# One transformer kernel on eight cores: the order of weight chunks, gate projections, means and norm sums

## What was changed

- Weight order: the first `w_wo` chunk is loaded ahead of the third late modulation, into the slot that held the second tap chunk (`dg`, 1); the other late modulations and the chunks behind take over the slot of the second late one. The slots of later chunks are renamed to match.
- Attention: in chunk 2 the next scores come ahead of both tap groups; gate projection `sg(0, 1)` stands in chunk 4 behind the convolution's mean, not in chunk 5; in chunk 7 the modulation comes ahead of the variance. ScalarE copies the retention output ahead of one silu.
- Gated branches: the second half's convolution mean is behind the first gate; the second gate of half 0 behind the first branch; VectorE finishes the third late modulation ahead of the retention's norm.
- FFN: the sums of the second half's squares come behind the first `Up` projection; the scaled inputs of that half are made in steps 1 to 3 instead of 0 to 3.

```diff
@@ -22,6 +22,7 @@
 NTAP = (8, 9, 9, 8)
 MODS = [(l, cc) for l in range(DEPTH) for cc in FIRST_MODS + tuple(range(4, 12))]
 FFN_MODS_AT = (12, 15, 19, 23, 27, 31, 35)
+FFN_H1 = {1: (0, 1), 2: (2, 3, 4), 3: (5, 6, 7)}
 H1_AT = (3, 0)
 UNITS = [(s, h, half) for half in range(2) for s in range(2) for h in range(4)]
 LN_KS = math.log(0.125)
@@ -182,17 +183,17 @@
 def _chunk_order():
 
     order = [(('ada', 0, cc), s) for s, cc in enumerate(FIRST_MODS)]
-    turn = (2, 3, 1, 0)
+    turn = (1, 3, 2, 0)
     for l in range(DEPTH):
         late = [('ada', l, cc) for cc in LATE_MODS[l]]
         names = [(('rk', l), 0), (('rq', l), 1)]
         if l == 0:
             names += [(('ada', l, 4), 2), (('ada', l, 5), 3)]
         names += [(('pool', l), 2), (('vv', l), 3), (('conv', l), 0), (('dg', l, 0), 1), (('dg', l, 1), 2), (('gu', l), 3),
-                  (late[0], 0), (late[1], 1), (late[2], 0)]
-        names += [(name, 2) for name in late[3:]]
-        names += [(('wo', l, 0), 1), (('wo', l, 1), 0), (('ffi', l, 0), 2), (('ada', l, 10), 3), (('ffi', l, 1), 3),
-                  (('ffi', l, 2), 1), (('ada', l, 11), 0), (('ffi', l, 3), 0)]
+                  (late[0], 0), (late[1], 1), (('wo', l, 0), 2), (late[2], 0)]
+        names += [(name, 1) for name in late[3:]]
+        names += [(('wo', l, 1), 0), (('ffi', l, 0), 1), (('ada', l, 10), 3), (('ffi', l, 1), 3),
+                  (('ffi', l, 2), 2), (('ada', l, 11), 0), (('ffi', l, 3), 0)]
         if l == 0:
             names.append((('ada', 1, FFN_MODS[0]), turn[0]))
         for jj in range(4, 11):
@@ -200,7 +201,7 @@
                 names.append((('ada', 1, FFN_MODS[jj - 3]), turn[(jj + 1) % 4]))
             names.append((('ffi', l, jj), turn[jj % 4]))
         names += [(('ffo', l, i // 8, i % 8), turn[(i + 3) % 4]) for i in range(16)]
-        order += [(name, (0, 2, 3, 1)[slot] if l else slot) for name, slot in names]
+        order += [(name, (0, 1, 3, 2)[slot] if l else slot) for name, slot in names]
     return order
 
 
@@ -654,14 +655,15 @@
                     pe_sg(e, l, 0, 0)
                 elif c == 5:
                     pe_mod(e, l, late[0])
-                    pe_sg(e, l, 0, 1)
                     pe_o_mean(e, l, 0, 0)
                 elif c == 6:
                     pe_sg(e, l, 1, 1)
                     pe_o_mean(e, l, 1, 0)
+                if c == 2:
+                    pe_scores(e, l, c + 1)
                 if c < 4:
                     pe_taps(e, l, c // 2, c % 2 * 2)
-                if c < 7:
+                if c < 7 and c != 2:
                     pe_scores(e, l, c + 1)
                 if c < 4:
                     pe_taps(e, l, c // 2, c % 2 * 2 + 1)
@@ -669,13 +671,13 @@
                         pe_sg(e, l, 1, 0)
                 elif c == 4:
                     pe_c_mean(e, l, 0)
+                    pe_sg(e, l, 0, 1)
                 elif c == 7:
+                    pe_mod(e, l, late[1])
                     pe_c_var(e, l, 0)
-                    pe_mod(e, l, late[1])
                     pe_o_var(e, l, 0, 0)
                     pe_o_var(e, l, 1, 0)
                 pe_read_out(e, l, c)
-            pe_c_mean(e, l, 1)
 
         def pe_gate(e, l, ti, half):
             pst = duo.take(e, 'gate', l, ti, half)
@@ -700,8 +702,9 @@
             def branch(ti, half):
                 pe_project(e, lambda kt: gu[:, kt, 2 + ti, :], l, 0, half, 'u', l, ti, half)
             pe_gate(e, l, 0, 0)
+            pe_c_mean(e, l, 1)
+            branch(0, 0)
             pe_gate(e, l, 1, 0)
-            branch(0, 0)
             pe_mod(e, l, late[2])
             branch(1, 0)
             pe_gate(e, l, 0, 1)
@@ -752,9 +755,9 @@
                 if j % 2 == 0 and half == 0:
                     e.wait_ge(*w_here(('ffi', l, j // 2)))
                 pe_project(e, lambda kt: wv[:, kt, 0, cols], l, 1, half, 'G', l, j, half, fine=(j == 0))
+                pe_project(e, lambda kt: wv[:, kt, 1, cols], l, 1, half, 'Up', l, j, half, fine=(j == 0))
                 if n == 0:
                     pe_stats(e, l, 1, 1)
-                pe_project(e, lambda kt: wv[:, kt, 1, cols], l, 1, half, 'Up', l, j, half, fine=(j == 0))
                 if n == 6:
                     pe_mod(e, l, 11)
                 elif l == 0 and n in FFN_MODS_AT:
@@ -980,9 +983,9 @@
             act_conv_out(e, l, 1, 0)
             act_conv_out(e, l, 1, 1)
             act_c_bf(e, l, 0)
-            act_sg(e, l, 1, 0)
             act_o_out(e, l, 0, 0)
             act_o_out(e, l, 1, 0)
+            act_sg(e, l, 1, 0)
             act_c_sq(e, l, 0)
             act_c_bf(e, l, 1)
             act_sg(e, l, 0, 1)
@@ -1021,16 +1024,15 @@
 
         def act_ffn(e, l):
             for n, (j, half) in enumerate(FFN_ORDER):
-                if n == 0:
+                if n == 1:
                     act_rs(e, l, 1, 1)
                 e.wait_ge(big.full.sem, big.full.at('G', l, j, half))
                 if n >= 2:
                     e.wait_ge(big.by_dve.sem, big.by_dve.at('Up', l, *FFN_ORDER[n - 2]))
                 e.activation(out=sgt[:, n % 2, :], in_=big.of('G', l, j, half)[:], func=AF.Silu).then_inc(
                     big.by_act.mark('G', l, j, half), 1)
-                if n < 4:
-                    act_shift(e, l, 1, 1, 2 * n)
-                    act_shift(e, l, 1, 1, 2 * n + 1)
+                for kt in FFN_H1.get(n, ()):
+                    act_shift(e, l, 1, 1, kt)
             if l == 0:
                 act_decay(e, 1)
             for kt in range(8):
@@ -1269,15 +1271,15 @@
                     dve_o_mean(e, l, 0, 0)
                     dve_o_mean(e, l, 1, 0)
             dve_mod_fin(e, l, late[1])
+
+        def dve_gated(e, l):
+            dve_gate(e, l, 0, 0)
             dve_c_mean(e, l, 1)
-
-        def dve_gated(e, l):
-            for ti in range(2):
-                dve_gate(e, l, ti, 0)
+            dve_gate(e, l, 1, 0)
             dve_c_norm(e, l, 0)
+            dve_mod_fin(e, l, LATE_MODS[l][2])
             dve_o_norm(e, l, 0)
             dve_u(e, l, 0, 0)
-            dve_mod_fin(e, l, LATE_MODS[l][2])
             dve_u(e, l, 1, 0)
             dve_ret_out(e, l, 0)
             for ti in range(2):
@@ -1315,9 +1317,8 @@
 
         def dve_ffn(e, l):
             for n, (j, half) in enumerate(FFN_ORDER):
-                if n < 4:
-                    dve_scale(e, l, 1, 1, 2 * n)
-                    dve_scale(e, l, 1, 1, 2 * n + 1)
+                for kt in FFN_H1.get(n, ()):
+                    dve_scale(e, l, 1, 1, kt)
                 e.wait_ge(big.full.sem, big.full.at('Up', l, j, half))
                 e.wait_ge(big.by_act.sem, big.by_act.at('G', l, j, half))
                 e.tensor_tensor(out=act[:, j, HS[half]], in0=big.of('Up', l, j, half)[:], in1=sgt[:, n % 2, :], op=ALU.mult).then_inc(
```

## The computation

```
sh1, sc1, ga1, sh2, sc2, ga2 = jnp.split(mod, 6, axis=-1)          # mod = silu(c) @ w_ada[l] + b_ada[l]
h = _rms_norm(x, g_norm1) * (1.0 + sc1) + sh1
proj = h @ w_in
a, uv, p, r = jnp.split(proj, [2 * GROUP_W, 4 * GROUP_W, 5 * GROUP_W], axis=-1)
ya = _conformer_conv(a, conv_dw, conv_b, conv_ln_g, conv_ln_b, conv_pw)   # conv, mean and variance, silu, @ pw
yb = _chunk_gmlp(uv, gmlp_ws, gmlp_b)                                     # u * (ws @ v + b)
yc = _multiscale_pool(p, pool_w, pool_scale)
yd, s_new = _retention(r, ...)                 # two scans over chunks of 128, mean, variance, times silu(g)
x = x + ga1 * (jnp.concatenate([ya, yb, yc, yd], axis=-1) @ w_out)
h = _rms_norm(x, g_norm2) * (1.0 + sc2) + sh2
gt, up = jnp.split(h @ w_ffn_in, 2, axis=-1)
x = x + ga2 * ((jax.nn.silu(gt) * up) @ w_ffn_out)
```

## Where the time went without the edit

| what | us |
|---|---|
| median of 3 runs | 858.09 (857.74 to 858.34) |
| the profiled execution's own time | 860.33 |
| span in that profile, slowest core (core 1) | 858.8 |
| spans, cores 0 to 7 | 849.0, 858.8, 856.2, 847.5, 846.9, 856.0, 847.9, 856.3 |
| TensorE busy, core 1 | 776.2 |
| TensorE idle on the first `w_ada` loads, core 1 | 36.7 |
| wait of the output projection on `w_wo`, cores 0, 1, 3, 4, 5, 7 | 1.7, 4.5, 0.7, 0.5, 2.6, 3.7 |
| TensorE's granted clock, core 1, 172 to 206 us and 206 to 385 us | 0.90 and 1.00 of full |

### Its profile

The page is one execution under the profiler, slowest core; times in us unless marked ns, Lnnn a source line. Parts: engine busy times, 40 slices in busy tenths (PEclk is TensorE's granted clock), DMA queues, the critical chain, the costliest instruction groups (busy, mean ns, idle before and its releaser), DMA issues.

```text
span 858.8 us, 14196 instructions; the slowest of 8 cores (846.9 to 858.8 us)
## 1 busy us (share of the span) xinstructions
PE 776.2 (90%) x5184; PEld 357.9 (42%) x5184; DVE 343.5 (40%) x577; ACT 305.7 (36%) x525; POOL 111.4 (13%) x140
## 2 busy tenths in 40 slices
PE   1157999879999999999999999989999999999994
PEld 0022445534444444444444444544444444444441
DVE  3155455756722222222235636675731221111143
ACT  3235236666721111132134336577731111111211
POOL 1010170310000100101110043310000000001100
PEclk9997999989999999999999999999999999999998
DMA  8979495597638987559989182676439352329993
GB/s 192 159 202 159 74 155 117 93 158 152 108 61 156 166 155 141 94 106 148 154 140 173 14 141 50 125 124 123 76 73 180 66 98 51 67 42 151 146 214 116
DMA packets 33538, 105.68 MB, mean 123 GB/s; under 512 B 2240, under 2 KB 2752, under 8 KB 33216
## 3 DMA queue, kind: packets, MB, share of 16 engines
q0 software_dynamic: 27712, 92.22, 64.3%
q1 hardware_dynamic: 5760, 12.55, 4.2%
HBM read 191.72 MB, written 5.24 MB: 229 GB/s over the span
## 4 chain that ended last, share of the span: by engine, by line
PE 78%; DMA 11%; DVE 4%; issue 3%; ACT 2%; POOL 1%; SPq 1%; DVEq 0%; ACTq 0%; POOLq 0%
PE ps L457 46%; PE ps L769 18%; PE ps L734 4%; PE ps L510 3%; DMA xT_sb<-xT 3%; DMA wring<-w_ada 3%; DMA wring<-w_wo 2%; DMA wring<-w_vv 1%; DMA wring<-w_rq 1%; PE ps L583 1%; DVE ntmp L1101 1%; PE ps L438 1%; PE ps L464 1%; PE ps L446 1%; DVE xT_sb L1313 1%
## 5 line engine op out<-in xcount | busy, mean ns | idle before, releaser
L457 PE MATMUL ps<-hT,wring 128*128 128x512 bf16 x1984 | 445.8, 381 | 10.4 <-DMA wring<-w_rk 7.3
L457 PEld LDWEIGHTS ps<-hT,wring 128*128 128x128 bf16 x1984 | 191.8, 98 | 245.6 <-issue 21.4
L769 PE MATMUL ps<-arena,wring 128*128 128x512 bf16 x704 | 152.6, 379 | 0.0
L1323 DVE TENSOR_TENSOR arena<-ps,arena 128x512 bf16<-128x512 f32 x88 | 60.9, 692 | 229.3 <-PE ps L457 228.4
L1029 ACT ACTIVATE arena<-ps 128x512 f32<-128x512 f32 x88 | 52.6, 598 | 237.5 <-PE ps L457 237.4
L769 PEld LDWEIGHTS ps<-arena,wring 128*128 128x128 bf16 x704 | 68.9, 98 | 83.0
L1313 DVE SCALAR_TENSOR_TENSOR xT_sb<-ps,mod,xT_sb 128x512 f32<-128x512 f32 x64 | 48.0, 750 | 136.4 <-PE ps L769 109.9
L808 ACT ACTIVATE sqb<-xT_sb 128x512 bf16<-128x512 f32 x80 | 47.1, 622 | 119.0 <-DVE xT_sb L1313 110.4
L734 PE MATMUL ps<-yTm,wring 128*128 128x512 bf16 x256 | 60.2, 390 | 5.2 <-DMA wring<-w_wo 4.5
L826 ACT ACTIVATE hT<-ntmp,mod 128x512 bf16<-128x512 f32 x64 | 43.1, 712 | 31.0 <-DVE ntmp L1101 30.5
L1398 POOL DMA_DIRECT2D wring<-w_ffi x22 | 15.7, 714 | 286.4 <-PE ps L438 218.8
(11 more groups left out here) (136 smaller groups left out, 534.7 us busy)
## 6 DMA issues: line engine op xcount, KB each, us to landing
wring<-w_ada POOLq DMA_DIRECT2D x24, 1024.0 KB, 14.9
wring<-w_ffi POOLq DMA_DIRECT2D x22, 1024.0 KB, 9.9
wring<-w_ffo POOLq DMA_DIRECT2D x32, 704.0 KB, 8.4
wring<-w_dg POOLq DMA_DIRECT2D x4, 1088.0 KB, 14.6
xT_sb<-xT SPq DMA_DIRECT2D x16, 256.0 KB, 12.4
wring<-w_wo POOLq DMA_DIRECT2D x4, 1024.0 KB, 15.0
yT<-xT_sb SPq DMA_DIRECT2D x16, 256.0 KB, 3.5
wring<-w_rk POOLq DMA_DIRECT2D x2, 1024.0 KB, 21.0
```

Source lines behind the costliest of these rows:

```text
L457: ins = e.matmul(pst[:], lhsT=wv_kt(kt), rhs=hT[:, kt, HS[half]], start=(kt == 0), stop=(kt == 7))
L769: ins = e.matmul(pst[:], lhsT=wv[:, j, :], rhs=act[:, j, HS[half]], start=(j == 0), stop=(j == 21))
L1323: e.tensor_tensor(out=act[:, j, HS[half]], in0=big.of('Up', l, j, half)[:], in1=sgt[:, n % 2, :], op=ALU.mult).then_inc(big.by_dve.mark('U ...
```

## Measured

Change in run time: -0.5%.

The changed kernel takes 852.93 us (median of 6 runs, 851.29 to 854.71) against 857.62 us (856.02 to 858.34) for the kernel before beside it: a ratio of 0.995, with a 95% interval of 0.994 to 0.996. That is a gain of 4.7 us where 10 us were forecast, and 0.4 us outside the range of 844 to 852.5 us. Medians and ratios here are of fast runs: four of the six kernels in the experiments had one run each that was 2.5 to 14% slower than their others, and it is left out.

The account below looks back on a forecast made before the run. TensorE was taken as the bound, 776 of 858.8 us busy on the slowest core. Gains of 12.9 us, less a late modulation and another slowest core, left 10 us: 848 us, 8 times in 10 between 844 and 852.5.

Parts of the forecast that it names:

- The early `w_wo` load frees 6.8 us: Layer 0's output projection: `w_wo` issued some 11 us earlier lands before it is needed, saving 4.3 us wait, about 2.5 clock.
- The load goes into a stretch without other loads, and the third modulation may land late: Attention's loads: `w_wo` meets no other loads; the third late modulation, sharing its queue, may cost about 1 us per layer.
- The second gate pair's wait for the transpose: Gated branches, both layers: finishing the modulation's transpose earlier frees the second gate pair's wait, 1.7 us in all.
- The FFN's sums free 2.6 us: FFN start: the stats matmuls' two waits are filled behind the first Up projection, 1.3 us a layer, 2.6 in all.
- Readouts and scores free 1.8 us: Attention: the moved gate projection fills about 1.2 us of readout waits; scores ahead of the taps fill 0.6 in all.
- The slowest core may change: Across cores: another core may become slowest, one whose wait for `w_wo` was 1 to 2 us shorter, reducing the gain.
- The forecast's own sum: Whole kernel: gains of 4.3 + 2.5 + 2.6 + 1.7 + 1.2 + 0.6 = 12.9 us, cut to 10 by the risks.
- The forecast's strongest way to the slower side: Both layers: third modulation lands 6 us late, VectorE and clock suffer, costing 15 us, for 861 us; chance of slower 0.03.

## Afterwards

### Why the prediction was wrong

The direction was right and the size was not: 10 us were forecast and 4.7 came. The main cause is that the third late modulation's load came late in layer 0, chiefly because the early load of the first `w_wo` chunk stood ahead of it in the same queue. The wait for `w_wo` in layer 0 (2.6 to 4.5 us on the later cores, the slower one of each pair of cores) became one of 2.7 to 3.9 us for `w_ada`, eleven microseconds earlier. With the modulation's matmuls reading weights that already lay in SBUF, and all loads kept, the kernel took 849.37 us and not 852.93 (ratios to before of 0.9909 and 0.995), which is 3.5 us of the 5.3 that were missing. With half the bytes of that `w_wo` chunk it took 850.17 us. And the new order alone, without the rest of the change, left the kernel where it was (ratio 0.9995, 0.9983 to 1.0008).

- **The early `w_wo` load frees 6.8 us (4.3 of wait, 2.5 of slow clock).** What was forecast at the output projection came: `w_wo` goes out right behind the window sums, lands at 167.6 us, and the output projection starts at once and at the fast clock. But the 6.8 us were taken from core 1, which waited longest (4.5 us; the others of the later four had 3.2, 2.6 and 3.7). In the median of the later cores it was 3.4 us of wait, and the stretch from the output projection to the FFN became 1.7 us shorter: 5.1 us. The forecast's allowance of 1 to 2 us for another slowest core covers that.
- **The load goes into a stretch without other loads, and the third modulation may land late, about 1 us in each layer.** This step failed, in layer 0 and by its size. The stretch was not free: the third modulation's load goes out 4.6 us behind `w_wo` and 5.3 us before `w_wo` has landed. The modulation waited 2.7 to 3.9 us on the later cores, and the matmuls behind it ran slow, for 1.1 to 1.6 us more. Counted from the first taps, in the median of the later cores, its load lands at 35.9 us where it landed at 33.1: it is issued 0.7 us later and is 2.0 us longer under way. And TensorE reaches its matmuls at 32.6 us where it came at 33.7, because of the gains ahead of it. A load that just made it leaves nothing to a consumer that is moved forward. Not all of it is the order's: with the old order of loads and all else of the change the later cores still waited 1.6 to 3.1 us for this modulation (the early cores not at all, where the whole change has 2.6 to 3.0 us), and 1.6 to 4.2 us for `w_wo` besides. In layer 1 the wait came as forecast, 0.9 to 1.2 us on the later cores, but it cost nothing that can be seen: with the old order there was no such wait, and the stretch from the first gate to the output projection took as long, 13.6 to 13.8 us.
- **The second gate pair's wait for the transpose, 1.7 us in both layers, is freed.** This failed too. That wait went, but nothing was won by it. From the first gate to the output projection layer 1 became 0.6 us longer and not 0.9 shorter; 0.4 us of that is the mean that now stands there. In layer 0 the stretch took 12.85 us before apart from its wait for `w_wo`, and 13.3 to 13.6 us, 0.4 of them the mean, with the modulation's load wait taken out. Where the modulation doesn't wait for its load, TensorE waits behind it for VectorE instead (0.6 us for the product of a gate and its branch on core 3, in layer 1 with the old order and in layer 0 with half of `w_wo`).
- **The FFN's sums free 2.6 us.** Right: 27.33 us became 26.04 us in both layers on every core, 2.58 us in all. With the old order of loads and all else of the change the kernel took 854.55 us (ratio 0.9966, some 2.9 us), and this is most of that gain.
- **Readouts and scores free 1.8 us.** About right: from the first taps to the first gate the later cores gained 1.5 us in each layer, of which 0.5 us is the mean that moved out of the stretch, so 2.0 us in both. How much each of the two gave was not measured alone. The stretch now also holds a wait of 0.8 to 1.0 us for VectorE's masks, new in both layers, at the modulation that now stands ahead of the variance.
- **The slowest core may change, and its wait for `w_wo` was shorter.** Right: one core of each pair is behind in every run, so the slowest core is one of four, and no single core's wait can be taken for the kernel's.

The forecast's own sum was also taken at its upper end: 12.9 less 2 for the modulation and 1 to 2 for the slowest core is 8.9 to 9.9 us, and 10 was written.

The stretches as measured on the later cores, with the moved mean where each profile has it: -2.6 for the FFN, -3.0 for the attention, -2.0 for the two from the output projection to the FFN, +1.7 for the two gated stretches, -5.9 us together in the profiles and 4.7 us in the timed runs.

The forecast's strongest way to the slower side named this very wait, but put it at 6 us in each layer. The largest seen for this chunk was 3.9 us in layer 0 with the whole change, and 5.3 us with the order alone.

What stays open: how much could be had if the modulation's matmuls were moved behind its load without any new wait. Two gates and two branches later they met VectorE instead (2.24 us in each layer) and the kernel took 853.97 us. In the FFN of layer 0, one later core then waited 2.4 us for `w_ffi`, and with the modulation's load wait taken out one waited 2.3 us, so part of any gain ahead of it may go there; that part was seen in the traces and not isolated. Why the later cores waited for the modulation even with the old order (in the median its load was issued 0.9 us later than before the change and was 0.9 us longer under way) was not isolated either.

### What to carry to other kernels

Where loads land one behind the other, 5.9 to 7.6 us apart here for 1 MB each, moving one forward moves back those behind it by what it still has to transfer when they are issued (here about 2 us, as `w_wo` had a start of 4.6 us: the modulation's load took 12.7 us from issue to landing, in the median of the later cores, and 10.6 us with the order of the two turned round). So list the landing and the first reader of every chunk in the stretch before the move, not only of the one that is waited for; a chunk that lands 0.2 us ahead of its reader has no slack, and also loses it when the work ahead of the reader gets shorter. A wait that goes is only won if nothing else ends at nearly the same time: here VectorE took the place of the transpose's wait and of the load's wait in layer 1. Take the size of a wait from several of the cores that set the time, not from the one that had it worst in one profile.

### What the runs showed of the hardware

- In all the runs compared, of the kernel before and of all others, one core of each pair of neighbours was later than the other: 5.1 to 7.5 us in the median of each kernel, 1.3 to 10.7 us at the ends, with the side changing from run to run. In the profile before, the early core 3 had its third late modulation chunk 8.6 us after the issue, and the late core 1 had it after 10.8 us. The Trainium skill ("HBM Reference", specifications) says that the two cores of a domain share its bandwidth. The pairs would fit that. The traces measure that loads take longer on the one core than on its neighbour; that sharing is the cause, and why it is uneven, was not looked into.
- TensorE's granted clock fell to the lower of its levels (1.2 of 2.4 GHz) after waits of 2.6 us and more on the later cores: after the change 32 matmuls behind a wait of 2.71 us took 1.6 us more than the same groups in layer 1, with a mean granted clock of 0.95 from 172 to 206 us on that core. After the wait of 4.47 us in the kernel before, the next groups cost about 2.7 us more (the first eight matmuls 3.57 us against 1.89, nearly twice). A wait of this kind cost, with what came behind it, 1.3 to 1.6 times its length. But its length alone doesn't tell: in the profile after the change the early cores 0, 4 and 6 waited 2.63 to 2.80 us at the same place and kept the full clock (1.00 from 171 to 180 us, against 0.81 on cores 1, 5 and 7), while with half of `w_wo` a wait of 1.82 us was followed by eight matmuls of 3.11 us.
